# Weight halves for more groups, with a longer lead, in a hybrid decoder layer on eight cores

## The chip, the cores and the metric

One Trainium2 chip, all 8 cores. Each core computes 128 of the 1024 tokens with all the weights. The metric is the device time in microseconds of the slowest core; less is better.

## The reference, cut to what matters

```
h = rmsnorm(x); proj = h @ w_in + b_in          # val | gate | pool_in | gate_a | gate_b, 1024 columns each
u = val * sigmoid(gate); u = causal_dwconv(u, 31 taps); u = layernorm(u); u = silu(u); ya = u @ conv_w_out
yb = pool_branch(pool_in)                       # trailing means over 2, 4, 8, 16 minus the token, maps, * scale
merged = sigmoid(gate_a) * ya + sigmoid(gate_b) * yb
x = x + merged @ mix_w_out
h = rmsnorm(x); u = causal_dwconv(h @ w_up, 3 taps); a, g = split(u); x = x + (gelu(a) * g) @ w_down
return rmsnorm(x)
```

All arrays are float32; D_MODEL and SEQ are 1024, D_FF is 2816.

## The kernel before

The weights stream from HBM as 124 groups of 128 x 1024 float32 (512 KB each), in the order of the list `GROUPS`: eight pairs g, v (conv gate and value), b0 to b7 (gate_b), p0 to p7 (pool input), a0 to a6 (gate_a), w0 and w1 (the pool maps), a7, o0 to o7 (conv output), x0 to x7 (mixing), and then the up groups u0 to u43 with the down groups d0 to d21 between them. A group's number in that list is the "step": every engine's queue is written out as a loop over the steps, and `AT["p", 1]` is the step of group p1. So what an engine does in one step stands in program order, and an instruction that waits holds up all that follows it on that engine.

Groups land in a ring of 18 buffers `raw` (SP's queue, L307). A "native" group is multiplied as float32 (L748, which gives two records for each product). A "split" group (the list `SPLIT`, 71 groups) is first cut into two bf16 halves: ScalarE makes the high half `w_hi` (L323), VectorE the low half `w_lo` = raw - w_hi (L497), both in rings of 13, and TensorE does three bf16 products for each float32 one (L751, L752, L753), with the input in halves too. The raw buffer of a split group is free once its low half is made; that of a native group once TensorE is done with it. `HI_STEP` and `LO_STEP` say in which step each half is made: 9 and 7 groups ahead of use up to the o groups, 8 and 6 in the x groups, and by a formula of its own from FFN_FROM (u0) on.

What stands around the change, by step:

- VectorE sums the 31 taps of a channel tile two steps after its v group (L541), the last one in step b1. In step p1 it takes the LayerNorm difference from the mean (L546), after that step's low halves. In step p5 it inverts the root and multiplies (L553). Pooled differences (L523) stand at p6, a0, a2, a4, ahead of the step's low halves; the low quarters of z, z_lo (L565), at a1 to a4; the branch products (L559) at w1 and a7, four each. `yb_done`, which they raise, is also what frees the banks of the maps' outputs.
- ScalarE takes the squares of the difference in step p1 (L360), the root in p5 (L332), swish in p6, p7 and a0 (L369), the high quarters z_hi at a0 to a3 (L377), and evicts every b, p and a group (L395, L393, L397). In a step the squares and the root come first, then the high halves, swish, z_hi and the eviction.
- GpSimd adds the squares up (L698, L699) and does the window sums of the pool branch (L663 to L675), which start after that.
- TensorE does the mean ahead of p0 and the variance ahead of p5 (L740), and otherwise one group after the other into six banks in turn. w3 and o0 share bank 0.
- In an x step VectorE adds the result to x (L580), multiplies by the norm's weight (L582), takes the previous tile's low part (L586), and then makes the step's low halves. ScalarE squares x1 (L426) and takes its high part (L428).

Here xg, z_hi and z_lo share memory, so ScalarE waits for the last native reader of xg before the first z_hi (`group_done`, a1).

Of the kernel before, what the change touches and what calls it, by code (L numbers as in the profile page):

```python
# [14 lines left out]
KT = DM // P  # L15
# [6 lines left out]
N = TAIL + OWN  # L22
# [35 lines left out]
AT = {g: n for n, g in enumerate(GROUPS)}  # L58
# [3 lines left out]


NATIVE_DOWNS = [c for c in range(FT - 2) if c % 2 == 0 or c in (7, 13)]
NATIVE = [AT[kind, c] for kind in "bp" for c in range(KT)] + [AT["x", c] for c in range(KT // 2)] + [AT["a", 0], AT["a", 1], AT["u", 5]] + [AT["d", c] for c in NATIVE_DOWNS]
SPLIT = [n for n, (kind, c) in enumerate(GROUPS) if kind in "bpaoxud" and n not in NATIVE]
NTH_SPLIT = {n: i for i, n in enumerate(SPLIT)}
SPLIT_DOWNS = [c for c in range(FT) if AT["d", c] in NTH_SPLIT]
# [2 lines left out]
RAW = 18  # L71
RING = 13

HI_AHEAD, LO_AHEAD = 9, 7
FR = 4
PR = 2
PR_LAG = 2
# [21 lines left out]
VAR_BEFORE = AT["p", 5]  # L99
STD_AT = AT["p", 5]  # L100
INV_AT = AT["p", 5]
SWISH_AT = [AT["p", 6], AT["p", 7], AT["a", 0]]
Z_AT = [AT["a", c] for c in (1, 2, 3, 4)]
YB_AT = (AT["w", 1], AT["a", KT - 1])
# [3 lines left out]
def lead(n, usual, least):  # L108

    if AT["x", 0] <= n < FFN_FROM:  # L110
        return usual - 1
    return usual if n < FFN_FROM else max(least, 7 - (n - FFN_FROM) // 9)
# [3 lines left out]
_hi, _lo = -NGROUPS, -NGROUPS  # L116
for _i, _g in enumerate(SPLIT):
    _hi = max(_hi, _g - lead(_g, HI_AHEAD, 3), SPLIT[_i - RING] + 1 if _i >= RING else _hi)
    _lo = max(_lo, _g - lead(_g, LO_AHEAD, 3) + (_g > FFN_FROM + 6), _hi)
    HI_STEP[_g], LO_STEP[_g] = _hi, _lo  # L120


# [28 lines left out]
def build(nc, x, par_in, gain_in, stream, out):  # L151
# [9 lines left out]
    with ctx:  # L161
# [57 lines left out]
        def place(o, w, a=0):  # L219
            return bank(BANK_OF[o], a, w)  # L220
# [9 lines left out]
        def par1(name, i=0):  # L230
            t = head_t if name in ("norm_mix", "b_in", "has_past") else par
            return t[:, _cols[name] + i:_cols[name] + i + 1]
# [84 lines left out]
        def _(act):  # L317
# [37 lines left out]
            for n, (kind, c) in enumerate(GROUPS[:MIX_FROM]):  # L355
                if n == SQUARE_AT:

                    for i, (k0, k1) in enumerate(HALVES):
                        act.wait_ge(ln_d, i + 1)
                        act.activation(ln_sq[:, k0:k1, :], acc[:, k0:k1, :], ACT.Square).then_inc(ln_sqd, 1)  # L360
                if n == STD_AT:
                    deviation(N, VAR_BANK, ln_var, ln_std)
                high_halves(n)
                if n in SWISH_AT:

                    third = SWISH_AT.index(n) * 3
                    for k in range(third, min(KT, third + 3)):
                        act.wait_ge(ln_n, k // (KT // 2) + 1)
                        act.activation(z[:, k, :], acc[:, k, :], ACT.Silu, bias=par1("ln_b", k), scale=par1("ln_g", k)).then_inc(z_done, 1)  # L369
                if n + 1 in Z_AT:  # L370

                    k0, k1 = QUARTERS[Z_AT.index(n + 1)]
                    if k0 == 0:

                        act.wait_ge(group_done, AT["a", 1] + 1)
                    act.wait_ge(z_done, k1)
                    act.activation(z_hi[:, k0:k1, :], z[:, k0:k1, :], ACT.Copy).then_inc(z_hi_done, 1)  # L377
                if kind in "gpba":
                    act.wait_ge(group_done, n + 1)
                    bias = par1("b_in", PART[kind] * KT + c)  # L380
                if kind == "g":
                    if c >= 2:

                        act.wait_ge(glu_done, c - 1)
                    if c == 0:
                        act.wait_ge(g0_scaled, 1)
                    act.activation(sig[:, c % 2, :], sig[:, 0, :] if c == 0 else place((kind, c), T), ACT.Sigmoid,
                                   bias=bias).then_inc(sig_made, 1)

                    act.wait_ge(sig_made, c + 1)  # L390
                    act.activation(sig[:, c % 2, 0:HALO], sig[:, c % 2, 0:HALO], ACT.Copy, scale=par1("has_past")).then_inc(sig_done, 1)
                elif kind == "p":
                    act.activation(pool_in[:, c, :], place((kind, c), PT), ACT.Identity, bias=bias).then_inc(pool_evicted, 1)  # L393
                elif kind == "b":
                    act.activation(sgb[:, c, :], place((kind, c), N), ACT.Sigmoid, bias=bias).then_inc(sgb_done, 1)  # L395
                elif kind == "a":
                    act.activation(sga[:, c, :], place((kind, c), N), ACT.Sigmoid, bias=bias).then_inc(sga_done, 1)  # L397
                if n == AT["g", 0]:
                    x_high_half(1)
                if n == AT["v", 0]:  # L400
                    act.wait_ge(par_loaded, 16)
                for m, k in act_taps(n):
                    act.wait_ge(glu_done, m + 1)
                    if m >= CONV_BUFS:

                        act.wait_ge(added, m - CONV_BUFS + 1)

                    act.activation(conv[m % CONV_BUFS][:, :, k], glu[:, m, k:k + N], ACT.Identity,  # L408
                                   bias=par1("conv_b", m) if k == 0 else 0.0, scale=par1("conv_w", m * TAPS + k)).then_inc(conv_a, 1)
# [78 lines left out]
        def _(vec):  # L488
# [27 lines left out]
            vec.tensor_tensor(glu[:, 0, :], place(("v", 0), T), rstd[:, 0:T], ALU.mult).then_inc(v0_scaled, 1)  # L516

            for n, (kind, c) in enumerate(GROUPS[:MIX_FROM]):
                if n in POOLED_AT:
                    g = POOLED_AT.index(n)  # L520
                    pair = slice(2 * g, 2 * g + 2)
                    vec.wait_ge(sums_done, g + 1)
                    vec.scalar_tensor_tensor(pooled[:, pair, :], pooled[:, pair, :], 1.0 / WINDOWS[g],  # L523
                                             pool_in[:, pair, PLEAD:PT], ALU.mult, ALU.subtract).then_inc(pooled_done, 1)
                lows(n)
                if kind == "v":
                    vec.wait_ge(sig_done, c + 1)
                    vec.wait_ge(group_done, n + 1)
                    if c == 0:
                        vec.wait_ge(v0_scaled, 1)  # L530
                    vec.scalar_tensor_tensor(glu[:, c, :], glu[:, 0, :] if c == 0 else place((kind, c), T), par1("b_in", PART[kind] * KT + c),  # L531
                                             sig[:, c % 2, :], ALU.add, ALU.mult).then_inc(glu_done, 1)
                    if c == 0:
                        for i, (k0, k1) in enumerate(HALVES):
                            vec.wait_ge(h_hi_done, i + 1)
                            vec.tensor_tensor(h_lo[:, k0:k1, :], xg[:, k0:k1, :], h_hi[:, k0:k1, :], ALU.subtract).then_inc(h_lo_done, 1)
                for m in range(KT):
                    if n == AT["v", m] + ADD_LAG:
                        vec.wait_ge(conv_a, (m + 1) * ACT_TAPS)
                        vec.wait_ge(conv_p, m + 1)  # L540
                        vec.tensor_reduce(acc[:, m, :], conv[m % CONV_BUFS], mybir.AxisListType.X, ALU.add).then_inc(added, 1)  # L541
                if n == DIFF_AT:

                    vec.wait_ge(ln_mean, 1)
                    for k0, k1 in HALVES:
                        vec.tensor_tensor(acc[:, k0:k1, :], acc[:, k0:k1, :], over_tiles(bank(STAT_BANK, 0, N), k1 - k0),  # L546
                                          ALU.subtract).then_inc(ln_d, 1)
                if n == INV_AT:

                    invert(N, ln_std, ln_inv)  # L550
                    vec.wait_ge(ln_inv, 1)
                    for k0, k1 in HALVES:
                        vec.tensor_tensor(acc[:, k0:k1, :], acc[:, k0:k1, :], over_tiles(rstd[:, 0:N], k1 - k0), ALU.mult).then_inc(ln_n, 1)  # L553
                if n in YB_AT:

                    for m in range(*HALVES[YB_AT.index(n)]):
                        vec.wait_ge(group_done, AT["w", m // (KT // 2)] + 1)
                        vec.wait_ge(sgb_done, m + 1)
                        vec.scalar_tensor_tensor(sgb[:, m, :], place(("w", m // 2), N, m % 2 * N), par1("scale", m),  # L559
                                                 sgb[:, m, :], ALU.mult, ALU.mult).then_inc(yb_done, 1)  # L560
                if n in Z_AT:

                    k0, k1 = QUARTERS[Z_AT.index(n)]
                    vec.wait_ge(z_hi_done, Z_AT.index(n) + 1)
                    vec.tensor_tensor(z_lo[:, k0:k1, :], z[:, k0:k1, :], z_hi[:, k0:k1, :], ALU.subtract).then_inc(z_lo_done, 1)  # L565
# [377 lines left out]
```

## Time and profile before

| | |
|---|---|
| time, median of 2 runs | 232.38 us (232.03 to 232.73) |
| the profiled execution | 232.35 us, span of its slowest core 230.5 us |
| spans of the eight cores | 228.1 to 230.5 us |
| TensorE, VectorE, ScalarE, GpSimd busy | 94%, 81%, 73%, 44% of the span |
| read from HBM | 66.56 MB, 291 GB/s over the span; q1's packets take 89.8% of the 16 DMA engines |

Times in the profile are counted from the first instruction of the core; the slowest core (6) is shown. A matmul record is longer than the distance to the next one, since they are pipelined: the cost of a group is read from the starts.

### The profile page before, as it was taken

To read this page: it belongs to the slowest core of one execution; us is meant where nothing else is said; L and a number is where in the kernel's file an instruction comes from. 1 tells how busy PE (TensorE), PEld (TensorE's weight loads), DVE (VectorE), ACT (ScalarE), POOL (GpSimd) and SP (SyncE) were. 2 spreads that over 40 slices of the span, in tenths; PEclk is the share of its full clock that TensorE was granted. 3 is DMA by queue.
4 is the path that set the end of the run, shared out by engine and by line. 5 is a ranking of instruction groups with operands and counts; after the bars stand their busy time and mean duration, and the time that the engine had idled before them with its cause. 6 is when DMAs were issued, how large, how long until landed. Compare 5 with 4: busy or idle time off the path is not lost.

```text
span 230.5 us, 5840 instructions; the slowest of 8 cores (228.1 to 230.5 us)
## 1 busy us (share of the span) xinstructions
PE 215.9 (94%) x2296; PEld 192.8 (84%) x2304; DVE 185.8 (81%) x267; ACT 167.2 (73%) x354; POOL 101.7 (44%) x81
## 2 busy tenths in 40 slices
PE   8899999999899999399999999999999999999990
PEld 8799999999899999399998797787688677767740
DVE  0289999998634969825898989999997997899972
ACT  4187989998168999218669698779677776786773
POOL 0018999999069910013465025642453233334320
PEclk9999999999999999769999999999999999999997
DMA  6999999999999999999999999999999999992002
GB/s 123 300 303 346 331 331 335 339 309 306 337 316 342 328 335 335 288 321 322 339 328 331 339 328 294 308 338 323 343 331 342 339 302 308 323 341 104 3 0 91
DMA packets 18746, 67.45 MB, mean 293 GB/s; under 512 B 2080, under 2 KB 2080, under 8 KB 18720
## 3 DMA queue, kind: packets, MB, share of 16 engines
q1 hardware_dynamic: 18720, 67.09, 89.8%
q8 instruction: 18, 0.29, 0.5%
q14 instruction: 8, 0.07, 0.2%
HBM read 66.56 MB, written 0.52 MB: 291 GB/s over the span
## 4 chain that ended last, share of the span: by engine, by line
PE 47%; DVE 28%; DMA 12%; ACT 9%; issue 2%; SPq 0%; DVEq 0%; ACTq 0%
PE ps L748 20%; DVE w_lo L497 18%; DMA raw<-in_stream 12%; PE ps L751 7%; PE ps L753 6%; PE ps L752 6%; PE ps L765 5%; DVE shared L626 5%; ACT w_hi L323 3%; ACT shared L369 1%; PE ps L762 1%; PE ps L763 1%; ACT shared L454 1%; DVE shared L582 1%; DVE shared L580 1%
## 5 line engine op out<-in xcount | busy, mean ns | idle before, releaser
L497 DVE TENSOR_TENSOR w_lo<-raw,w_hi 128x1024 bf16<-128x1024 f32 x71 | 88.7, 1264 | 6.7 <-ACT w_hi L323 6.7
L323 ACT ACTIVATE w_hi<-raw 128x1024 bf16<-128x1024 f32 x71 | 74.2, 1047 | 2.8 <-DMA raw<-in_stream 2.8
L751 PE MATMUL ps<-h_lo,w_hi 128*128 128x130 bf16 x368 | 64.2, 220 | 2.0 <-DVE w_lo L497 1.2
L748 PE MATMUL ps<-xg,raw 128*128 128x160 f32 (+2 forms) x512 | 64.7, 289 | 0.0
L748 PEld LDWEIGHTS ps<-xg,raw 128*128 128x128 f32 x512 | 64.4, 190 | 0.0
L753 PE MATMUL ps<-h_hi,w_lo 128*128 128x130 bf16 x368 | 64.1, 219 | 0.0
L752 PE MATMUL ps<-h_hi,w_hi 128*128 128x130 bf16 x368 | 64.1, 219 | 0.0
L724 POOL TENSOR_TENSOR shared<-shared 128x128 f32<-128x128 f32 x22 | 26.4, 1202 | 57.8 <-DVE shared L626 29.8
L686 POOL TENSOR_TENSOR shared<-glu,par 128x2470 f32<-128x2470 f32 x8 | 38.1, 4811 | 16.8 <-DVE glu L531 16.8
L751 PEld LDWEIGHTS ps<-h_lo,w_hi 128*128 128x128 bf16 x368 | 35.7, 97 | 8.7 <-DVE w_lo L497 5.3
L752 PEld LDWEIGHTS ps<-h_hi,w_hi 128*128 128x128 bf16 x368 | 35.9, 98 | 3.8 <-issue 3.6
L541 DVE TENSOR_REDUCE acc<-shared 128x130 f32<-128x4030 f32 x8 | 34.8, 4349 | 1.6 <-POOL shared L686 1.6
L753 PEld LDWEIGHTS ps<-h_hi,w_lo 128*128 128x128 bf16 x368 | 35.6, 97 | 0.0
L408 ACT ACTIVATE shared<-glu,par 128x130 f32<-128x130 f32 x96 | 32.7, 515 | 3.4 <-DVE glu L531 3.0
L626 DVE SCALAR_TENSOR_TENSOR shared<-ps,par,shared 128x128 f32<-128x128 f32 x82 | 28.3, 348 | 6.2 <-ACT shared L454 4.8
L454 ACT ACTIVATE shared<-ps,par 128x128 f32<-128x128 f32 x41 | 18.4, 450 | 12.3 <-PE ps L753 12.2
L765 PE MATMUL ps<-raw,shared 128*128 128x512 f32 x48 | 23.2, 606 | 0.0
L751 PE MATMUL ps<-xg,w_hi 128*128 128x130 bf16 x88 | 17.6, 239 | 3.6 <-issue 3.6
L752 PE MATMUL ps<-xg,w_hi 128*128 128x130 bf16 x88 | 17.6, 238 | 0.0
L753 PE MATMUL ps<-xg,w_lo 128*128 128x130 bf16 x88 | 17.5, 238 | 0.0
L707 POOL TENSOR_TENSOR shared<-shared 128x130 bf16<-128x130 f32 x8 | 4.6, 574 | 25.8 <-ACT shared L423 25.8
L765 PEld LDWEIGHTS ps<-raw,shared 128*128 128x128 f32 x48 | 8.2, 190 | 5.7 <-issue 5.7
(114 smaller groups left out, 279.5 us busy)
## 6 DMA issues: line engine op xcount, KB each, us to landing
raw<-in_stream SPq DMA_DIRECT2D x124, 512.0 KB, 15.1
glu<-in_gain SPq DMA_DIRECT2D x1, 512.0 KB, 14.0
out<-sg SPq DMA_DIRECT2D x2, 256.0 KB, 2.4
head<-in_x SPq DMA_DIRECT2D x1, 352.0 KB, 3.6
par<-in_par SPq DMA_DIRECT2D x1, 328.0 KB, 10.8
head<-in_x SPq DMA_DIRECT2D x1, 320.0 KB, 5.7
```

The source lines that it names most:

```text
L323: act.activation(half_of(w_hi, n), raw_of(n), ACT.Copy).then_inc(hi_done, 1)
L408: act.activation(conv[m % CONV_BUFS][:, :, k], glu[:, m, k:k + N], ACT.Identity, bias=par1("conv_b", m) if k == 0 else 0.0, scale=par1("co ...
L497: vec.tensor_tensor(half_of(w_lo, m), raw_of(m), half_of(w_hi, m), ALU.subtract).then_inc(lo_done, 1)
L541: vec.tensor_reduce(acc[:, m, :], conv[m % CONV_BUFS], mybir.AxisListType.X, ALU.add).then_inc(added, 1)
L626: vec.scalar_tensor_tensor(up_conv[:, c % (2 * FR), :], u[:, k:k + OWN], par1("ffn_w", f * FTAPS + k), up_conv[:, c % (2 * FR), :], ALU.mu ...
L686: pool.tensor_tensor(conv[c % CONV_BUFS][:, :, ACT_TAPS:TAPS].rearrange("p n k -> p k n"), windows(glu[:, c, ACT_TAPS:ACT_TAPS + N], POOL_ ...
L724: pool.tensor_tensor(prod[:, p % FR, :], up_conv[:, (c - 1) % (2 * FR), :], up_conv[:, c % (2 * FR), :], ALU.mult).then_inc(prod_done, 1)
L748: return nc.tensor.matmul(dst, raw_of(n)[:, j * P:(j + 1) * P], x[0], start=start, stop=stop, skip_group_check=shared)
L751: nc.tensor.matmul(dst, hi, x_lo, start=start, stop=False, skip_group_check=shared)
L752: nc.tensor.matmul(dst, hi, x_hi, start=False, stop=False, skip_group_check=shared)
L753: return nc.tensor.matmul(dst, lo, x_hi, start=False, stop=stop, skip_group_check=shared)
L765: mm = nc.tensor.matmul(down_acc(h), x[0], half(raw_of(n), h), start=False, stop=c == FT - 1, skip_group_check=True)
```

## The change

p3 to p7, a0 and a1 go from native to split, so that 78 groups are split and all a groups are. Halves up to the o groups are made 10 and 8 steps ahead (9 and 7 in the x groups), but no low half before step b5. VectorE's branch products stand ahead of the low halves of their step. The first z_hi waits for p2, which is now the last reader of xg.

```diff
-NATIVE = [AT[kind, c] for kind in "bp" for c in range(KT)] + [AT["x", c] for c in range(KT // 2)] + [AT["a", 0], AT["a", 1], AT["u", 5]] + [AT["d", c] for c in NATIVE_DOWNS]
+NATIVE = [AT[kind, c] for kind in "b" for c in range(KT)] + [AT["p", c] for c in range(3)] + [AT["x", c] for c in range(KT // 2)] + [AT["u", 5]] + [AT["d", c] for c in NATIVE_DOWNS]
...
-HI_AHEAD, LO_AHEAD = 9, 7
+HI_AHEAD, LO_AHEAD = 10, 8
...
+FIRST_LO = AT["b", 5]
...
     _hi = max(_hi, _g - lead(_g, HI_AHEAD, 3), SPLIT[_i - RING] + 1 if _i >= RING else _hi)
-    _lo = max(_lo, _g - lead(_g, LO_AHEAD, 3) + (_g > FFN_FROM + 6), _hi)
+    _lo = max(_lo, FIRST_LO, _g - lead(_g, LO_AHEAD, 3) + (_g > FFN_FROM + 6), _hi)
...
-                        act.wait_ge(group_done, AT["a", 1] + 1)
+                        act.wait_ge(group_done, AT["p", 2] + 1)
...
             for n, (kind, c) in enumerate(GROUPS[:MIX_FROM]):
+                if n in YB_AT:
+
+                    for m in range(*HALVES[YB_AT.index(n)]):
+                        vec.wait_ge(group_done, AT["w", m // (KT // 2)] + 1)
+                        vec.wait_ge(sgb_done, m + 1)
+                        vec.scalar_tensor_tensor(sgb[:, m, :], place(("w", m // 2), N, m % 2 * N), par1("scale", m),
+                                                 sgb[:, m, :], ALU.mult, ALU.mult).then_inc(yb_done, 1)
                 if n in POOLED_AT:
...
-                if n in YB_AT:
-
-                    for m in range(*HALVES[YB_AT.index(n)]):
-                        vec.wait_ge(group_done, AT["w", m // (KT // 2)] + 1)
-                        vec.wait_ge(sgb_done, m + 1)
-                        vec.scalar_tensor_tensor(sgb[:, m, :], place(("w", m // 2), N, m % 2 * N), par1("scale", m),
-                                                 sgb[:, m, :], ALU.mult, ALU.mult).then_inc(yb_done, 1)
```

## Rows read from the trace of the kernel before

**Rows 1.** The page: busy time of TensorE, and the low halves.

```profile
PE 215.9 (94%) x2296; PEld 192.8 (84%) x2304; DVE 185.8 (81%) x267; ACT 167.2 (73%) x354; POOL 101.7 (44%) x81
...
L497 DVE TENSOR_TENSOR w_lo<-raw,w_hi 128x1024 bf16<-128x1024 f32 x71 | 88.7, 1264 | 6.7 <-ACT w_hi L323 6.7
```

**Rows 2.** The chain of waits, 69.8 to 73.7 us: start, length, what.

```profile
69.84 1.06 ACT w_hi L323
...
71.17 0.96 ACT w_hi L323
72.12 0.27 ACT pool_in L393
72.41 1.28 ACT L332
```

**Rows 3.** TensorE's timeline: start, length, line, shape, count [idle before].

```profile
47.80 11.33 PE L748 MATMUL ps<-xg,raw 128*128 128x130 f32 x100
...
60.74 10.10 PE L748 MATMUL ps<-xg,raw 128*128 128x146 f32 x80
70.67 0.61 PE L740 MATMUL ps<-shared,mean_w 128*128 128x130 f32 x4
...
80.65 0.22 PE L751 MATMUL ps<-h_lo,w_hi 128*128 128x130 bf16 x1
...
87.45 3.80 PE L748 MATMUL ps<-pooled,raw 128*128 128x130 f32 x32
...
96.19 0.27 PE L751 MATMUL ps<-xg,w_hi 128*128 128x130 bf16 x1 [3.58 <-issue]
```

**Rows 4.** VectorE's timeline, 56 to 96 us.

```profile
56.01 4.35 DVE L541 TENSOR_REDUCE acc<-shared 128x130 f32<-128x4030 f32 x1 [0.60 <-POOL shared L686]
60.94 1.30 DVE L546 TENSOR_TENSOR acc<-acc,ps 128x520 f32<-128x520 f32 x2 [0.58 <-PE ps L740]
...
75.11 1.52 DVE L553 TENSOR_TENSOR acc<-acc,rstd 128x520 f32<-128x520 f32 x2
...
88.25 4.62 DVE L497 TENSOR_TENSOR w_lo<-raw,w_hi 128x1024 bf16<-128x1024 f32 x4
92.79 1.13 DVE L559 SCALAR_TENSOR_TENSOR sg<-ps,par,sg 128x130 f32<-128x130 f32 x4
...
94.97 1.13 DVE L559 SCALAR_TENSOR_TENSOR sg<-ps,par,sg 128x130 f32<-128x130 f32 x4
```

**Rows 5.** ScalarE's timeline, 63 to 94 us.

```profile
63.21 1.15 ACT L360 ACTIVATE shared<-acc 128x520 f32<-128x520 f32 x2
65.54 1.06 ACT L323 ACTIVATE w_hi<-raw 128x1024 bf16<-128x1024 f32 x1 [1.18 <-DMA raw<-in_stream]
...
76.61 1.27 ACT L369 ACTIVATE shared<-acc,par 128x130 f32<-128x130 f32 x3
...
81.19 0.41 ACT L377 ACTIVATE xg<-shared 128x260 bf16<-128x260 f32 x1
...
93.19 0.40 ACT L397 ACTIVATE sg<-ps,head 128x130 f32<-128x130 f32 x1
```

**Rows 6.** GpSimd's timeline, 64 to 82 us.

```profile
64.44 1.29 POOL L698 TENSOR_TENSOR shared<-shared 128x520 f32<-128x520 f32 x1 [7.13 <-ACT shared L360]
...
71.11 1.65 POOL L671 TENSOR_TENSOR pooled<-window_sums 128x260 f32<-128x260 f32 x1
...
74.79 0.62 POOL L671 TENSOR_TENSOR pooled<-window_sums 128x260 f32<-128x260 f32 x1
...
81.42 0.25 POOL L675 TENSOR_TENSOR pooled<-pooled,par 128x32 f32<-128x32 f32 x1
```

**Rows 7.** VectorE's timeline in the x groups.

```profile
114.33 2.58 DVE L497 TENSOR_TENSOR w_lo<-raw,w_hi 128x1024 bf16<-128x1024 f32 x2
...
125.02 0.28 DVE L580 TENSOR_TENSOR shared<-ps,head 128x130 f32<-128x130 f32 x1
```

**Rows 8.** A stretch: busy us of PE, PEld, DVE, ACT, POOL, granted clock, DMA share, GB/s.

```profile
94.97:102.00 7.03, 5.81 (x56) 5.84 (x56) 3.38 (x11) 0.31 (x1) 0.43 (x1) 0.51 1.01 284
```

## The prediction, made before the changed kernel ran

> **What bounds the kernel now.** I read the page first: TensorE is busy for 94% of the span and 71 low halves cost VectorE 1.26 us each [rows 1]. That share hides stages with different limits, so I went on to the chain of waits. Between about 70 and 96 us it does not run through TensorE: from 69.84 us it is ScalarE without a gap (high halves, evictions, table loads) [rows 2], and then VectorE. The timelines of the three engines say how that stretch ends. TensorE runs the a and w groups without waiting until about 92.6 us and then stands still for 3.58 us, until 96.19 [rows 3]. The code tells why: o0 writes bank 0, which holds the last maps output, and its eviction is the second block of branch products (L559). VectorE does four low halves, the first products, one more low half, the second products, and ends at 96.1 [rows 4]. That work is itself late because the last quarter of z_lo waits for ScalarE's copies, which start at 81.19 [rows 5]. So the stage is set by ScalarE, then VectorE; TensorE has 3.6 us to spare in it. In the mixing stage (x groups) VectorE is late again: it does two low halves in one step at 114.33 and is still behind at 125.02 [rows 7]. Behind that, the up and down groups follow a rhythm that the change does not touch, since `lead` ignores the usual lead from FFN_FROM on.
>
> **TensorE's part of the change.** A native group of 130 columns is 16 records of 0.113 us, 1.81 us; one of 146 columns is 16 of 0.126 us, 2.02 us; five split groups (a2 to a6) take from 80.65 to 87.45, 1.36 us each [rows 3]. A split p group has 146 columns: between 1.36 us and, in proportion to columns, 1.53; I take 1.53. Five p groups save 5 x 0.49 = 2.4 us, a0 and a1 save 2 x 0.45 = 0.9, together 3.3 us. All of it lies ahead of the 3.58 us wait, so it moves the end only if what ends that wait also moves forward. It does not:
>
> **Seven low halves ahead of the LayerNorm difference.** New low halves p3 to a1 belong to the steps from b5 to p1, and `lows(n)` stands ahead of the difference (L546) of step p1. VectorE is busy with the last conv sum until 60.36 (56.01 + 4.35) and did the difference at 60.94 [rows 4]. Now seven low halves stand between. In a run of four they take 4.62 us, 1.14 us from start to start [rows 4]. Their high halves don't hold them much: the raw weights of a2 arrive at 65.5 us [rows 5]; at 331 GB/s, of which the page shows many slices, 512 KB take 1.6 us, so those of p3 are there at about 54 and those of a1 at about 64, and ScalarE was idle in between. So the seven end at about 68.3, and the difference runs from 68.3 to 69.6, 7.3 us later than before. Bounds: 8.2 us late (each at the mean of 1.26 [rows 1]) and 7.3, since none of the seven can start ahead of 60.36. What is queued behind it:
> ScalarE stands at its squares, ahead of that step's high half; they were at 63.21 and took 1.15 us [rows 5]; now they end at 70.2.
> GpSimd's two sums took 64.44 to 66.5 [rows 6]; now 70.3 to 72.4. TensorE's variance product stood ahead of p5 at 70.67 with no wait [rows 3]; now TensorE comes there at 69.9 and waits 2.5 us. That alone gives away most of what the first split groups saved; the later ones win 0.5 us each again.
>
> **ScalarE.** It gets seven more high halves at 0.96 us. Those of p3 to a2 fit where it was idle waiting for data. From 70.2 it is full: four pairs of a high half and an eviction (0.96 + 0.27 [rows 2]) to 75.1, table load 1.28 and root 0.37 to 76.8, against 72.41 for the load before: 2.7 us late. VectorE's reciprocal (1.0) and first multiply (0.76 [rows 4]) lead to 78.6, and swish starts there instead of at 76.61 [rows 5]: 2.0 us late. The larger lead puts one more high half ahead of the first z_hi: 0.96. The z_hi copies therefore start at 84.2 instead of 81.19, and the last quarter is as late, 3.0 us. TensorE feels it as short waits for banks (a6 waits for a0's eviction at 86.3), and a7 ends at about 94.6, when before it was 92.6.
>
> **Branch products first.** Behind the last z_lo there were 4 + 1 low halves around the products; with a lead of 8 and the products ahead of the step's low half it is 3 + 1. That saves one, 1.14 us. The products moved past wait for w0 and w1, which are done by 90.2 and 93.0, before VectorE gets there at 94.7. So the last products end at 96.1 + 3.0 - 1.1 = 98.0, and o0 starts **1.9 us later** than before, with a TensorE wait of about 3.4 us. Bounds: 0.2 us late, if swish and z_hi lose only what the data for a4 (69.84) imposed; 3.0 late, if the low half saved is lost to waits.
>
> **What it gives back.** x4's low half moves from step o6 to o5, and every one up to u0's moves too, so that the step with two low halves now has one. VectorE then meets x7 just when TensorE ends it instead of 1.1 us later [rows 7]; 0.15 us is lost at o7, where the mg multiply comes a little later. Gain **1.0 us** (0 to 1.14), and everything from u0 on follows.
>
> **The queues.** SP issues some loads earlier (slots of p3 to a6 are freed by a low half), but loads land at the same pace, as the page shows the DMA engines full there: nothing. The ring of 13 makes o0's high half wait for p3, done at about 68 and wanted at 82: nothing. z_hi waits for p2 instead of a1, both long done.
>
> **Sum.** Against the profiled execution's own 230.5 us span: +1.9 - 1.0 = 231.4, with 1.85 us around it 233.2. The median shown, 232.38, equals that execution's 232.35. That is +0.4%, and a measurement of this kernel can tell about 2% from no change.
>
> **TensorE's clock.** After the 3.58 us wait the granted clock is at 1.2 instead of 2.4 GHz in the stretch 94.97 to 102 (0.51 [rows 8]) and the first o groups take 1.2 to 2.9 us longer. The new wait is nearly as long, so I leave this unchanged, and take 1.6 us either way into the range. If the new wait at p5 also drops the clock, p5 to p7 take some 1.7 us more, which ScalarE's lateness covers (p5's eviction is at 76.8 anyway).
>
> **Rivals.** (1) *The difference's delay is absorbed.* ScalarE was idle until the data of a4 at 69.84 in any case. If the low halves run quicker or the difference comes sooner than I count, z_hi is only 1.4 us late, o0 starts 0.3 us late, the x stage gives 1.0 back, and with less standing still the slow clock stretch may shrink by up to 1.6: 230.1 to 231.7. For it: TensorE's 3.3 us are real. Against it: the order of `lows` and the difference within step p1. (2) *GpSimd's window sums become the bound.* The same kind of operation took 1.65 us at 71.11, while VectorE did a low half, and 0.62 at 74.79, when it did not [rows 6]. The window sums start 6 us later and now meet three low halves that were elsewhere. With the old total of 14.7 us they end at 87.2, and the last pooled difference is wanted at 89.4: covered. If every one of the 18 operations went at the slow rate (about 24 us), they would end at 96.4, 7 us too late, w1 and the second products with them: 240 us. It decides from 2.2 us of growth on. Against it: VectorE stands idle for several stretches between 75 and 88. The Trainium skill, "GPSIMD Engine Reference", section Specifications, says that GpSimd shares its SBUF interfaces with VectorE, with contention for instructions with two SBUF inputs, which a low half is; by it, more low halves beside the sums mean longer sums; by the sum above this is hidden. (3) *The change doesn't shorten TensorE's groups*, if the p groups in halves ran no faster than native: 2.4 us less saved, but in a place with 3.4 us of spare time; the same 233.2.
>
> **How the numbers follow.** Forecast 0.62 (its own range 231.8 to 234.8); rival 1 0.24; rival 2, in part or full, 0.11, of which 0.05 over 237.0; the rest 0.03. The range takes in rival 1 from 230.6 on and the smaller part of rival 2: 230.6 to 235.4. Faster by over 2% (below 227.7) would need the whole wait before o0 and the slow clock behind it to go: 0.03. Slower by over 2% (above 237.0): 0.05. Within: 0.92.
>
> **What would show it.** In the new profile: L546 at about 68 us behind seven low halves; a TensorE wait of 2 to 3 us ahead of the variance product; no idle ScalarE from 70 to 95; the second products ending near 98; a wait ahead of o0 of about 3.4 us; o7 about 1.9 us later than before; x7 to u0 shorter by 1. If the difference comes before 65 us, or o0 starts before 96, the forecast's chain is wrong. The same distance from u3 to the last product as before would confirm that the rest stands.

## The result: 1% slower

The changed kernel took 234.58 us against 232.56 for the kernel before: ratio 1.0101, 95% interval 1.0075 to 1.0127. A second comparison on another chip gave 1.0100 (1.0068 to 1.0132). The forecast was 233.2 against 232.38, +0.4%: the direction was right, the size a little over a third. One execution of the kernel before, of 260.65 us, is a slow one and is left out of the ratio. Both intervals lie above 1, and the difference is well under the 2% that the prediction took as clear.

The profile after, of its slowest core (3). TensorE's timeline, the rows that answer to [rows 3]:

```profile
73.56 1.23 PE L741 MATMUL ps<-shared,mean_w 128*128 128x130 f32 x4 [3.62 <-POOL shared L700]
...
98.86 0.22 PE L752 MATMUL ps<-xg,w_hi 128*128 128x130 bf16 x1 [2.87 <-issue]
```

A line below `...` follows later in the same view. The variance product now waits 3.62 us for GpSimd, and o0 begins at 98.86 instead of 96.19. VectorE's timeline, the answer to [rows 4]:

```profile
56.04 4.35 DVE L549 TENSOR_REDUCE acc<-shared 128x130 f32<-128x4030 f32 x1 [0.62 <-POOL shared L687]
60.31 8.03 DVE L498 TENSOR_TENSOR w_lo<-raw,w_hi 128x1024 bf16<-128x1024 f32 x7
68.25 1.29 DVE L554 TENSOR_TENSOR acc<-acc,ps 128x520 f32<-128x520 f32 x2
...
83.39 0.45 DVE L531 SCALAR_TENSOR_TENSOR pooled<-pooled,pool_in 128x260 f32<-128x260 f32 x1 [1.55 <-POOL pooled L676]
...
97.64 1.12 DVE L525 SCALAR_TENSOR_TENSOR sg<-ps,par,sg 128x130 f32<-128x130 f32 x4
```

Seven low halves in one run, the difference behind them at 68.25, the second products ending at 98.76. In between, at 83.39, the second pooled difference has waited 1.55 us for GpSimd; it is VectorE's last wait before the products. ScalarE, the answer to [rows 5]:

```profile
77.75 0.38 ACT L394 ACTIVATE pool_in<-ps,head 128x146 f32<-128x146 f32 x1 [0.97 <-PE ps L754]
...
79.45 1.27 ACT L370 ACTIVATE shared<-acc,par 128x130 f32<-128x130 f32 x3
...
85.00 0.40 ACT L378 ACTIVATE xg<-shared 128x260 bf16<-128x260 f32 x1
```

Swish starts 2.8 us later than before, z_hi 3.8. GpSimd, the answer to [rows 6]:

```profile
70.30 1.53 POOL L699 TENSOR_TENSOR shared<-shared 128x520 f32<-128x520 f32 x1 [12.95 <-ACT shared L361]
71.91 1.60 POOL L700 TENSOR_TENSOR shared<-shared 128x260 f32<-128x260 f32 x1
...
87.32 1.11 POOL L676 TENSOR_TENSOR pooled<-pooled,par 128x32 f32<-128x32 f32 x1
```

Two stretches (columns as in [rows 8]): around the wait at p5, and behind the wait at o0.

```profile
72.00:79.00 7.00, 5.44 (x41) 5.38 (x42) 5.92 (x6) 5.99 (x10) 6.69 (x6) 0.52 0.98 345
97.00:103.00 6.00, 4.14 (x45) 4.17 (x46) 3.63 (x9) 0.31 (x1) 0.43 (x1) 0.72 0.94 275
```

TensorE was granted 1.2 GHz twice, for a part of each stretch (means 0.52 and 0.72). In the first of them the kernel before ran at 2.4 GHz on every core. In the x groups, the answer to [rows 7]:

```profile
114.23 1.22 DVE L498 TENSOR_TENSOR w_lo<-raw,w_hi 128x1024 bf16<-128x1024 f32 x1
...
125.78 0.29 DVE L581 TENSOR_TENSOR shared<-ps,head 128x130 f32<-128x130 f32 x1
```

x7 ends on TensorE at 125.75, and VectorE is there at 125.78: no lateness is left. From the end of o7 to that of u0 the kernel before needs 17.85 us on every core and this one 17.0. From the end of u0 to the end of the span both take 102.7 to 103.0 us.

### The profile page after: what moved, and what is told of

Read it like the earlier page. It is cut to its first block, busy times and chain, and to the rows that moved or that the text cites. A ratio compares the mean times of both kernels' runs of the same rounds, so it can differ in the third digit from the quotient of the medians.

```text
span 230.7 us, 5981 instructions; the slowest of 8 cores (228.5 to 231.1 us)
## 1 busy us (share of the span) xinstructions
PE 214.0 (93%) x2360; PEld 190.0 (82%) x2360; DVE 195.5 (85%) x274; ACT 174.5 (76%) x361; POOL 103.6 (45%) x81
## 4 chain that ended last, share of the span: by engine, by line
PE 34%; DVE 30%; POOL 19%; issue 7%; DMA 4%; ACT 4%; SPq 1%; DVEq 0%; ACTq 0%; POOLq 0%
DVE w_lo L498 18%; POOL shared L687 12%; PE ps L752 7%; PE ps L754 7%; PE ps L753 7%; PE ps L766 5%; PE ps L749 5%; DVE shared L627 5%; DMA raw<-in_stream 4%; POOL window_sums L669 3%; DVE acc L549 2%; POOL pooled L672 1%; POOL pool_in L664 1%; PE ps L762 1%; PE ps L764 1%
## 5 line engine op out<-in xcount | busy, mean ns | idle before, releaser
L498 DVE TENSOR_TENSOR w_lo<-raw,w_hi 128x1024 bf16<-128x1024 f32 x78 | 97.8, 1273 | 1.2 <-ACT w_hi L324 1.2
L324 ACT ACTIVATE w_hi<-raw 128x1024 bf16<-128x1024 f32 x78 | 81.7, 1047 | 2.9 <-DMA raw<-in_stream 2.9
L752 PE MATMUL ps<-h_lo,w_hi 128*128 128x130 bf16 (+1 forms) x424 | 75.9, 223 | 2.1 <-DVE w_lo L498 1.2
L753 PE MATMUL ps<-h_hi,w_hi 128*128 128x130 bf16 (+1 forms) x424 | 75.8, 222 | 0.0
L754 PE MATMUL ps<-h_hi,w_lo 128*128 128x130 bf16 (+1 forms) x424 | 75.7, 222 | 0.0
L749 PE MATMUL ps<-xg,raw 128*128 128x160 f32 (+2 forms) x400 | 51.0, 290 | 0.0
L749 PEld LDWEIGHTS ps<-xg,raw 128*128 128x128 f32 x400 | 50.8, 190 | 0.0
L752 PEld LDWEIGHTS ps<-h_lo,w_hi 128*128 128x128 bf16 x424 | 41.7, 98 | 8.9 <-DVE w_lo L498 5.3
L753 PEld LDWEIGHTS ps<-h_hi,w_hi 128*128 128x128 bf16 x424 | 41.9, 99 | 3.8 <-issue 3.6
L754 PEld LDWEIGHTS ps<-h_hi,w_lo 128*128 128x128 bf16 x424 | 41.6, 98 | 0.0
```

The costliest lines, as they stand in the source:

```text
L324: act.activation(half_of(w_hi, n), raw_of(n), ACT.Copy).then_inc(hi_done, 1)
L498: vec.tensor_tensor(half_of(w_lo, m), raw_of(m), half_of(w_hi, m), ALU.subtract).then_inc(lo_done, 1)
L749: return nc.tensor.matmul(dst, raw_of(n)[:, j * P:(j + 1) * P], x[0], start=start, stop=stop, skip_group_check=shared)
L752: nc.tensor.matmul(dst, hi, x_lo, start=start, stop=False, skip_group_check=shared)
L753: nc.tensor.matmul(dst, hi, x_hi, start=False, stop=False, skip_group_check=shared)
L754: return nc.tensor.matmul(dst, lo, x_hi, start=False, stop=stop, skip_group_check=shared)
```

## The experiments

Spans of one core are compared where the granted clock differs between cores or chips: in the first group below mostly six of the eight cores, in the second all eight, were granted 0.81 of the full clock for long stretches, which lifts nearly every time to 242 to 252 us. Cores 0 and 1 of the first group ran at full clock nearly throughout in most runs (mean over 0.97); "full-clock cores" are those. For the kernel before they took 228.6 us (median of 24 spans), its limited cores 247.0 (64). Where a span or an instruction is compared with the same core of the kernel before, that core ran on another chip.

**One part at a time on the kernel before.** *The products alone:*

```diff
+                if n in YB_AT:        # the block, now ahead of L523 and lows(n)
...
-                if n in YB_AT:        # was behind them
```

> The kernel before with the branch products ahead of the step's low halves alone. Order theory: one low half less ahead of the second products, which end 1.1 us sooner (95.0), TensorE's wait ahead of o0 is 2.4 us instead of 3.6, and everything behind follows: 1.1 us less, up to 2.5 if the slow clock behind the wait shrinks too. Rival (the low half moved behind the products is late for its own group instead, or the next wait takes its place): no difference over 0.3 us.

Full-clock cores: 226.0 us (24 spans), 2.6 less. Core 0:

```profile
92.65 1.13 DVE L524 SCALAR_TENSOR_TENSOR sg<-ps,par,sg 128x130 f32<-128x130 f32 x4
...
93.88 0.22 PE L751 MATMUL ps<-xg,w_hi 128*128 128x130 bf16 x1 [2.11 <-issue]
```

o0 waits 2.11 us where the same core of the kernel before waited 3.56. The products end 1.7 and 1.6 us sooner on the two cores (93.8 and 94.2 against 95.5 and 95.8). On core 0 the slow clock followed all the same; on core 1 it did not (granted 1.00 from 93 to 100). Part of the 2.6 is the clock: among spans with a like mean clock (0.984 to 0.990) the two kernels are 1.3 us apart (227.3, 6 spans, against 228.6, 14). On limited cores: 246.1 against 247.0.

*The leads alone:*

```diff
-HI_AHEAD, LO_AHEAD = 9, 7
+HI_AHEAD, LO_AHEAD = 10, 8
```

> The kernel before with leads of 10 and 8 alone. Order theory: the difference stays at 61 us, since no low half stands ahead of it; one more high half ahead of z_hi makes the products 1 to 1.5 us later; the x groups give 1.0 back (one step with two low halves is gone): within 0.6 us of the kernel before. Rival (the lead does the harm): the 1% loss of the whole change shows here too, 2 us.

Full-clock cores 229.4 us (12 spans), 0.8 more; the time over all cores 249.37 against 249.26. That is more than the 0.6 us of the expectation and less than the 2 us of its rival. The products end 0.9 us later on core 0 and 1.4 on core 1, and the stretch from o7 to u0 is 0.8 us shorter. What is left of the 0.8 goes with the clock: the seven spans with a mean clock over 0.984 have a median of 228.2 us, the five below it 230.6. The lead is not what does most of the harm.

*The split groups alone:*

```diff
-HI_AHEAD, LO_AHEAD = 10, 8      # of the changed kernel, and the products behind lows(n) again
+HI_AHEAD, LO_AHEAD = 9, 7
```

> The seven more split groups alone: leads 9 and 7, products behind the step's low halves as before. Order theory: six low halves stand ahead of the difference instead of seven, z_hi is 1.7 us late instead of 3, the products lose 1.7 us, and the x groups give nothing back: 1.7 to 3 us more than before (234 to 235.5), a part of it from a slow clock at p5. Rival (the longer lead is what does the harm): no more than 0.5 us over the kernel before.

Only two spans are at full clock (232.6 and 229.9), too few for a time. But cores 0 and 1 of the profiled run were at full clock up to 95 us, and core 0 shows:

```profile
97.82 1.12 DVE L560 SCALAR_TENSOR_TENSOR sg<-ps,par,sg 128x130 f32<-128x130 f32 x4
...
99.04 0.27 PE L752 MATMUL ps<-xg,w_hi 128*128 128x130 bf16 x1 [5.28 <-issue]
```

The products end 3.4 us later than on the same core before (95.5) and on core 1 2.5 us later, where 1.7 was expected. With the lead (+0.9 and +1.4) and the products (-1.7 and -1.6) the three parts sum to +2.6 and +2.3; the changed kernel shows +2.6 and +2.5 on these cores. On the six cores that were limited early the same edit was a gain: 243.6 us against 247.0. But cores 0 and 1, in the profiled execution at full clock in the changed stretch and limited from about 96 us on, took 247.5 to 249.0 us in five of the six executions, and so the time of the whole kernel was 250.69 us against 249.26. The columns of core 3, clock limited, and core 0, not:

```profile
61.00:79.00 18.00, 18.00 (x154) 17.94 (x153) 11.97 (x11) 11.35 (x19) 7.17 (x7) 0.81 0.97 329
79.00:96.00 17.00, 17.00 (x244) 17.00 (x242) 13.69 (x18) 16.93 (x31) 8.69 (x14) 0.81 1.00 331
```

```profile
61.00:79.00 18.00, 15.51 (x195) 15.28 (x195) 16.28 (x16) 14.34 (x23) 9.06 (x9) 1.00 0.99 340
79.00:94.00 15.00, 14.21 (x207) 13.52 (x204) 13.32 (x16) 14.97 (x29) 7.90 (x12) 1.00 1.01 337
```

At 0.81 TensorE is busy in all 35 us, so what it saves counts; at 1.00 it has holes, and the other two are nearly full, VectorE with 16.28 of 18 us in the first stretch, ScalarE with 14.97 of 15 in the second.

**The order, in the changed kernel.** *The difference ahead of the low halves of p1:*

```diff
-FIRST_LO = AT["b", 5]
+FIRST_LO = AT["p", 1]
...
+                if n == DIFF_AT:      # the block, now ahead of lows(n)
```

> The changed kernel with one thing moved: the LayerNorm difference stands ahead of the low halves of step p1, and none is made before that step (FIRST_LO is p1). Order theory (the difference, 7.3 us late, is what holds up ScalarE, GpSimd and the end of the stage): difference at 61 us, squares end at 68 instead of 70, wait ahead of the variance at most 1 us instead of 3.6, no slow clock there, second products end near 96 instead of 98.8, time 3 us less than the changed kernel and about 1 us less than the kernel before (231.5). Load theory (seven more halves on ScalarE and VectorE are too many wherever they stand): the products end at 98 again and the time stays within 0.7 us of 234.6.

The difference came at 60.0 us on core 1, and nothing was won: full-clock cores 230.4 us (16 spans), 1.9 over before, and products at 97.7 there and 98.2 on core 0. VectorE's queue on that core:

```profile
60.00 1.30 DVE L537 TENSOR_TENSOR acc<-acc,ps 128x520 f32<-128x520 f32 x2 [0.58 <-PE ps L741]
61.22 15.19 DVE L498 TENSOR_TENSOR w_lo<-raw,w_hi 128x1024 bf16<-128x1024 f32 x11
76.33 0.95 DVE L492 RECIPROCAL rstd<-std 128x130 f32<-128x130 f32 x1
...
82.47 0.45 DVE L531 SCALAR_TENSOR_TENSOR pooled<-pooled,pool_in 128x260 f32<-128x260 f32 x1 [1.55 <-POOL pooled L676]
```

The eleven low halves, 1.38 us apart and not 1.14, now stand ahead of the reciprocal; the root had been there at 73.6. GpSimd's two sums of squares took 2.28 and 1.60 us beside these low halves, and its window sums again held VectorE for 1.55 us, at 82.47. The waits had only moved. So:

*The whole statistic early:*

```diff
-SQUARE_AT = AT["p", 1]
-VAR_BEFORE = AT["p", 5]
-STD_AT = AT["p", 5]
-INV_AT = AT["p", 5]
+SQUARE_AT = AT["b", 7]
+VAR_BEFORE = AT["p", 4]
+STD_AT = AT["p", 4]
+INV_AT = AT["p", 4]
...
+                if n == DIFF_AT: ...  # difference, reciprocal and multiply ahead of lows(n)
+                if n == INV_AT: ...
```

> The changed kernel with the whole LayerNorm statistic taken out from behind the low halves: difference ahead of the low halves of p1 (none is made before), squares at b7, variance product and root at p4, reciprocal and multiply ahead of the low half of p4. With the difference alone moved, 11 low halves in a row (61.2 to 76.4 us) stood ahead of the reciprocal instead. Theory (the queue position of the statistic behind the run of low halves is the loss): on a core at full clock no TensorE wait over 1 us ahead of the variance, swish by 77.5 instead of 79, first z_hi by 82.5 instead of 84.4, second products near 96.5 instead of 98.2, o7 at 108 to 109 instead of 111, time 2 to 3 us under the changed kernel's 234.6. Rival (the amount of halves is the loss): the products stay at 98 or later, because 9 low halves still precede the reciprocal and ScalarE has the same work.

At the limited clock it equals the kernel before (1.0007, 0.9988 to 1.0026), which decides nothing about full clock. Once more, on a chip at full clock:

> The statistic ahead of the low halves, in the changed kernel. At full clock, order theory: swish by 77.5, second products near 96.5, 2 to 3 us under the changed kernel. Load theory: a run of 9 low halves stretched by GpSimd's sums precedes the reciprocal, swish at 78 or later, products at 97.5 or later, within 1 us of the changed kernel. At a mean clock of 0.89 it was equal to before (1.0007), so there the move costs more than the split groups give.

1.0106 of before (1.0080 to 1.0132), 233.97 us: no better than the changed kernel. Yet the wait at p5 is gone, z_hi starts at 82.5 on the profiled core (4), and a7 ends at 93.2; on the same core of the changed kernel on this chip (run `changed_again`, below) these were 83.8 and 94.5. The products end at 97.7 all the same (97.8 there); over the eight cores their median is 97.4 against 97.9, 0.5 us sooner for a z_hi that starts 1.6 us sooner. This row says why:

```profile
60.66:97.70 37.04, 29.75 (x396) 28.59 (x394) 37.01 (x42) 30.62 (x54) 21.23 (x20) 0.99 1.00 335
```

VectorE is busy for 37.01 of the 37.04 us between the difference and the last product, and the distance is 37.0 to 37.1 us on all eight cores. The low halves of this kernel, of the changed one and of the one before, in the same stretch:

```profile
L498 DVE TENSOR_TENSOR w_lo<-raw,w_hi 128x1024 bf16<-128x1024 f32 x21 | 29.5, 1444 | 0.0
```

```profile
L498 DVE TENSOR_TENSOR w_lo<-raw,w_hi 128x1024 bf16<-128x1024 f32 x21 | 27.1, 1329 | 0.5 <-ACT w_hi L324 0.5
```

```profile
L497 DVE TENSOR_TENSOR w_lo<-raw,w_hi 128x1024 bf16<-128x1024 f32 x14 | 17.8, 1292 | 6.1 <-ACT w_hi L323 6.1
```

(Early statistic, 60 to 98 us; after, 60.4 to 98.8; before, 60.4 to 96.1.) Seven more cost 9.3 us. In this stretch VectorE had waited for 10.8 us in all before the change, 6.1 of them for high halves, and waits for 3.4 us after it. With the early statistic nothing is left, because there the same 21 low halves take 2.4 us more, with more of GpSimd's sums beside them.

**The products still earlier.** The low halves behind the products belong to o groups that come several steps later:

```diff
-YB_AT = (AT["w", 1], AT["a", KT - 1])
+YB_AT = (AT["a", 6], AT["w", 0])
```

On the kernel before, with the products ahead of `lows(n)` and the x groups' own shorter lead taken out of `lead`; and on the changed kernel, with nothing else.

> The kernel before with the branch products ahead of the low halves of steps a6 and w0 (three and two steps earlier), and leads of 9 and 7 kept in the x groups too. The low halves behind are not wanted until o4. Theory: the products end at about 92.7 us, when TensorE ends a7, so the 3.6 us wait ahead of o0 goes, and with it the slow clock behind it; x groups 0.9 us shorter: o7 at 104 to 105 on a core at full clock, 4 to 6 us less in all (227 to 228). Rival (the next wait takes its place: o1 waits for a7's eviction, or mg for the low halves left over): 2 us less or smaller.

> The changed kernel with the products at the same early place (ahead of the low halves of a6 and w0). Theory: they end at 96 to 96.5, but a7 itself ends only at 95 to 96, held up by ScalarE's evictions, so TensorE's wait ahead of o0 nearly goes and still o0 starts 3 us later than in the same edit of the kernel before: 1.5 to 2.5 us under the changed kernel, and 3 to 4 us over the early products without the seven split groups. Rival (TensorE's 3.3 us saved by the split groups show once the wait is gone): equal to or below the early products on the kernel before.

At the limited clock: 0.9836 of before (0.9814 to 0.9859) without the split groups and 0.9754 (0.9732 to 0.9775) with them. The changed kernel with its products behind the low halves was there too:

> The changed kernel with one part undone: the branch products stand behind the step's low halves again. Theory: one low half (1.14 us) more ahead of the second products, which end at 99.3 instead of 98.2 on a core at full clock, and the time is 1.1 us over the changed kernel's. Rival: the products wait for w1 anyway, and nothing changes.

It took 0.9938 of before (0.9916 to 0.9959); the changed kernel itself was not in this group, so its expectation against that one is not decided, but the split groups with the longer lead paid at this clock. Then all on a chip at full clock:

> The changed kernel once more, beside the others of this group, because the granted clock decides. With the kernel before, cores at 2.4 GHz throughout take 228.7 us and cores granted 0.81 of it for long stretches 247; in such stretches the seven split groups alone gave 3.4 us (243.6). Theory (at full clock the low halves and ScalarE set the end of the a and w groups, below it TensorE does, so the 3.3 us saved on TensorE appear only there): 1% slower than before where the mean clock is near 0.98, and 1 to 2% faster than before where it is 0.87 to 0.9. Rival (the change loses 1% whatever the clock): 1% slower in both.

> The early products on the kernel before. Theory at full clock: products end near 92.7 us, no wait ahead of o0, no slow clock behind it, 4 to 6 us under before (226.5 to 228.5). At a mean clock of 0.89: 4 us under before, as it was (0.984).

> The changed kernel with early products. Theory at full clock: a7 ends at 95 to 96, held up by ScalarE, so it is 2 to 4 us over the early products without the split groups (229 to 232). At a mean clock of 0.89: 2 us under them, as it was (0.975 of before). Rival (TensorE's saved time shows at every clock): below them in both.

| mean granted clock | changed | early products | the same with the split groups |
|---|---|---|---|
| 0.97 to 1.00 | 1.0100 (1.0068 to 1.0132) | 0.9763 (0.9736 to 0.9789), 226.24 us | 0.9939 (0.9909 to 0.9970), 230.03 us |
| 0.89 | not run | 0.9836 | 0.9754 |

The changed kernel was not run at 0.89, so the half of its expectation that says 1 to 2% faster there stays open. At full clock the kernel with early products beats both others. Its VectorE and TensorE, on the slowest core (5):

```profile
92.11 1.13 DVE L522 SCALAR_TENSOR_TENSOR sg<-ps,par,sg 128x130 f32<-128x130 f32 x4
93.15 4.62 DVE L495 TENSOR_TENSOR w_lo<-raw,w_hi 128x1024 bf16<-128x1024 f32 x4
...
93.33 0.22 PE L749 MATMUL ps<-xg,w_hi 128*128 128x130 bf16 x1 [0.30 <-issue]
```

```profile
93.00:100.00 7.00, 6.70 (x119) 6.70 (x119) 6.83 (x14) 1.85 (x5) 0.87 (x2) 1.00 0.97 290
```

0.30 us of waiting instead of 3.58 (0.29 to 0.61 on the eight cores, before 3.25 to 4.24), and the clock stays at 2.4 GHz. The edit also lengthened the lead in the x groups; from the end of o7 to that of u0 it takes 17.5 us on seven of the eight cores against 17.85, so some 0.4 of the 5.4 us between the means come from there. With the split groups, a7 ends only at 94.9, o0 still waits for the products (1.2 to 1.5 us), and the 3.6 us wait at p5 with the slow clock behind it is there on all eight cores:

```profile
96.23 0.22 PE L752 MATMUL ps<-xg,w_hi 128*128 128x130 bf16 x1 [1.38 <-issue]
```

## Why the prediction was right in direction and small in size

**TensorE's groups.** The split p groups took 1.52 us (1.53 said), a0 and a1 1.36, and the 3.3 us they save did not bring o0 forward at full clock: borne out, and the rival that denied the saving fell.

**The difference.** Said 68.3 behind seven low halves; 68.25. The squares ended at 70.2, as said.

**The wait at p5.** Said 2.5 us, measured 3.62. The mis-sized terms are GpSimd's two sums of squares, taken at their old durations: the second took 0.74 us before and 1.60 now, beside a low half, the first 1.29 and 1.53. I used the stretched durations in rival 2 and the short ones here.

**TensorE's clock at p5.** I wrote that a drop there would be covered by ScalarE's lateness. The drop came on seven of the eight cores, and on the slowest p5 ended at 77.72, ScalarE stood idle 0.97 us for its eviction and swish started at 79.45, not 78.6. So at z_hi it was not covered: counted from the start of the difference, z_hi starts 15.8 us later on core 5, where the clock did not drop, and 16.7 on the cores with the longest drop (0, 3, 6, 7). At the products it was covered: they end 30.4 us behind the difference on core 5 and 30.5 on those four, and 30.3 to 30.5 on all sixteen cores of the two profiles of the changed kernel. Cores 3 and 6 end last because their difference came 0.7 us later than core 5's, and not by their clock.

**The products.** Said 98.0; measured 97.8 to 98.8 on the eight cores, against 95.1 to 96.4 before: 1.9 us said, 2.3 measured between the medians of the cores. What it gives back: 1.0 said, 0.85 measured. The medians of the cores' spans then differ by 1.2 us (said: 0.9).

**What the sum took as fixed.** It added 1.85 us around the longest span, for both kernels. Time minus longest span is 1.74 to 1.86 us in all 66 executions with recorded spans of the kernels without the seven split groups, whatever the clock, and 1.90 to 3.50 in all 65 with them (mean 2.8 for the changed kernel in the comparison above, 2.4 in the second one). So of the 2.4 us by which that second comparison is slower, 1.9 lie within the longest span and 0.5 outside every span. This term, put at nothing without a reason, is the largest miss of the sum in the comparison above, about 1 us; what it consists of no trace shows.

**The cause named for it.** "The stage is set by ScalarE, then VectorE" holds for the kernel before, where z_lo waits 1.10 and 1.03 us for z_hi:

```profile
81.63 0.43 DVE L565 TENSOR_TENSOR xg<-shared,xg 128x260 bf16<-128x260 f32 x1 [1.10 <-ACT xg L377]
```

In the changed kernel the last thing that VectorE is shown to wait for is GpSimd's second window sum, about 1.55 us on every core of both profiles, and from there to the end of the second products it is busy for 15.16 of 15.37 us. On the slowest core z_hi would have held it until 85.4 anyway, and z_lo starts there at 85.43:

```profile
85.43 0.74 DVE L566 TENSOR_TENSOR xg<-shared,xg 128x260 bf16<-128x260 f32 x1
```

On core 5, however, z_hi was ready at 83.8 and z_lo started at 84.6, so there GpSimd's sum set the products. The time was nearly right although the chain behind it was only in part the one I named, and that is luck. Nor did I make the sum of VectorE's work from the difference to the products. Its terms were in view: 21 low halves at 1.26 us and 9.6 us of other work by the profile before, 36 us, which from 60.4 us end at about 96.5, only 1.5 us below my 98.0. It would not have changed the forecast, but it says how little an earlier statistic can win; the 0.5 us that it won are less still, since the low halves took longer there.

**The rivals.** Rival 1, the delay absorbed, did not come. Rival 2, GpSimd's window sums, came in a small part: they ended at 88.4 (87.2 said with the old total; 1.1 of the difference is the late start, as they took 14.9 us and not 14.7), and VectorE waited 1.55 us for the second of them. I called them covered by comparing only the last one with the last pooled difference. The Trainium skill, "GPSIMD Engine Reference", section Specifications, names the shared SBUF interfaces; the trace agrees (0.74 us against 1.60 for the same sum beside a low half).

**What is not settled.** The fall of the granted clock behind a given wait differs between cores with the same wait, so the slowest core carries some of it by chance. Why kernels with the seven split groups take 0.1 to 1.7 us more outside the spans stays open. And the split groups with both the early statistic and the early products were not run: without the wait at p5 a7 ended at 92.2 to 93.7 us on the eight cores, near the 91.9 to 92.7 of the kernel before, so part of what these groups cost beside the early products may be that wait and not their amount.

## What to carry to other kernels

Work that is moved off the busiest engine needs a sum of the receiving engine's work over the stretch up to the next join, not only a place in its queue; a new order moved the waits here and won 0.5 us at the products, and nothing in the time. Look also at the first item that a third engine delivers into that queue, and not only at the last: GpSimd's second window sum held VectorE here. At a join, put what the other engine waits for ahead of work whose use is steps away: that was worth 2.4% here (5.4 us, of which some 0.4 belong to the x groups' longer lead), more than the 3.3 us that the split groups save on TensorE. And look at the granted clock before choosing what to unload: beside early products the same seven groups, with the longer lead, cost 1.8% at full clock (ratios 0.9939 and 0.9763) and gained 0.8% at 0.89 (0.9754 and 0.9836).

## What the runs showed of the hardware that was not expected

Low halves and GpSimd's sums slow each other: eleven low halves beside the sums were 1.38 us apart, four alone 1.14 [rows 4]; the sum of 260 elements took 1.60 us beside them and 0.74 alone. The granted clock fell to 1.2 GHz behind a TensorE wait of 3.6 us at p5 on 20 of 24 cores, and behind one of 3.25 to 4.24 us ahead of o0 on all eight cores of the kernel before; yet core 2 of the changed kernel kept 2.4 GHz behind 3.58 us there. Of the waits between 2.0 and 2.5 us, those of 2.03 and 2.11 us were followed by 1.2 GHz, one of 2.12 and two of 2.49 were not, and those of 0.3 to 1.5 us on none of sixteen cores. And a chip may grant 0.81 of the clock for long stretches, on all eight cores or on six, two of them on the same die as the two at full clock, which turned the sign of what the split groups are worth.
